# Moving twelve steps of expert rows forward: context steps beside three more jobs, gathered steps ahead of the build

### What does this kernel compute?

```python
q = (xb @ w_query).reshape(t, PEER_HEADS, 2, HALF_KEY)            # 8 heads
s = jnp.einsum('thik,hink->thin', q, sub_keys)
v_half, i_half = lax.top_k(s, TOPK)                               # 16 of 128, twice
cand = (v_half[:, :, 0, :, None] + v_half[:, :, 1, None, :]).reshape(t, PEER_HEADS, TOPK * TOPK)
top_v, top_pos = lax.top_k(cand, TOPK)
idx = jnp.take_along_axis(cand_idx, top_pos, axis=-1)
g = jax.nn.softmax(top_v, axis=-1)
act = jax.nn.gelu(jnp.einsum('thkd,td->thk', expert_u[idx], xb))
return jnp.einsum('thk,thkd->td', g * act, expert_v[idx])
```

### Which lines change?

FO1, GA0 and GA1 of the latents' tail get two context steps per tile instead of one: 24 instead of 12 in the three jobs. The heads of the whole tiles then have 16 context steps beside them instead of 28, and 32 apart steps instead of 24. APART_EARLY rises from 27 to 31, so that 63 apart steps stand ahead of the build instead of 51. Three searches of the gathered tiles move one head earlier, and one search that stood at step 66 (behind the build) stands at step 62 (ahead of it). The function that places ScalarE's gate work is adapted to the new counts.

```diff
-WITH = {"FO1": (1, 1, 1, 1), "GA0": (1, 1, 1, 1), "GA1": (1, 1, 1, 1), "Z0": (2, 2, 2, 2), "Z1": (2, 2, 2, 2),
+WITH = {"FO1": (2, 2, 2, 2), "GA0": (2, 2, 2, 2), "GA1": (2, 2, 2, 2), "Z0": (2, 2, 2, 2), "Z1": (2, 2, 2, 2),
         "Z2": (2, 2, 2, 2), "Z3": (2, 2, 2, 2), "GB0": (3, 3, 3, 3), "SO0": (2, 2, 2, 2), "SO1": (2, 2, 2, 2),
         "GB1": (3, 3, 3, 3), "SO2": (2, 2, 2, 2), "SO3": (2, 2, 2, 2), "WO0": (2, 2, 2, 2), "WO1": (2, 2, 2, 2)}
 TOPS_AT = {2: 2, 8: 3, 14: 4, 20: 5, 26: 6, 32: 7}
...
 ASTEPS = 2 * PICKS + APART_LEAD
-CTX_BESIDE = (5, 5, 5, 5, 4, 4, 0, 0)
-APART_BESIDE = (0, 0, 0, 0, 0, 8, 8, 8)
-APART_TOP_BESIDE = {3: 0, 5: 1, 7: 2}
-APART_TOP_AT = {16 * n - 14: n for n in range(3, 2 * PH)}
-APART_EARLY = 27
+CTX_BESIDE = (4, 4, 4, 4, 0, 0, 0, 0)
+APART_BESIDE = (0, 0, 0, 0, 8, 8, 8, 8)
+APART_TOP_BESIDE = {2: 0, 4: 1, 6: 2}
+APART_TOP_AT = {16 * n - (14 if n != 5 else 18): n for n in range(3, 2 * PH)}
+APART_EARLY = 31
...
         step = after_step(n)
-        if step < START_1:
+        if step + 8 < START_1:
             where = ("first", 54 + 4 * n)
         elif step < START_BETWEEN:
-            where = ("build", (step - START_1) * UNITS // sum(APART_BUILD))
+            where = ("build", max(0, step - START_1) * UNITS // sum(APART_BUILD))
```

### Where does the old version spend its time?

The page is one execution under the profiler, slowest core; times in us unless marked ns, Lnnn a source line. Parts: engine busy times, 40 slices in busy tenths (PEclk is TensorE's granted clock), DMA queues, the critical chain, the costliest instruction groups (busy, mean ns, idle before and its releaser), DMA issues.

```text
span 2781.8 us, 26766 instructions
## 1 busy us (share of the span) xinstructions
PE 2351.8 (85%) x8858; PEld 1474.3 (53%) x8858; DVE 1839.6 (66%) x3451; ACT 613.7 (22%) x1483; POOL 1153.3 (41%) x944
## 2 busy tenths in 40 slices
PE   6998888899999998999879999666999999999100
PEld 1354544544555544578468888554666666444000
DVE  0335767744100569787779997998677676567997
ACT  0113442522211113311222112473001111000010
POOL 0002312221000125776532235434577777576675
PEclk9899999999999999999989999888999999999655
DMA  7601110213284558999765688658999999999897
GB/s 272 218 31 37 47 38 30 68 38 126 75 280 166 177 198 301 381 380 395 267 257 190 239 313 323 244 182 301 399 404 400 393 397 366 399 395 395 304 384 281
DMA packets 236965, 701.59 MB, mean 252 GB/s; under 512 B 20912, under 2 KB 45616, under 8 KB 235568
## 3 DMA queue, kind: packets, MB, share of 16 engines
q0 software_dynamic: 112896, 411.09, 39.6%
q1 hardware_dynamic: 123232, 286.40, 28.4%
q10 hardware_dynamic: 720, 2.62, 0.2%
HBM read 686.93 MB, written 13.11 MB: 252 GB/s over the span
## 4 chain that ended last, share of the span: by engine, by line
DVE 28%; PE 27%; DMA 17%; POOL 15%; issue 9%; ACT 3%; DVEq 0%; SPq 0%; ACTq 0%; POOLq 0%
PE bank L877 11%; DMA arena<-in_peer_v,arena 9%; POOL arena L1637 7%; POOL arena L1645 6%; DVE arena L2017 4%; PE bank L731 4%; DMA arena<-in_peer_u,arena 3%; DVE arena L1995 3%; DVE arena L2164 2%; PE bank L772 2%; DVE arena L1803 2%; DMA arena<-in_w_ada 2%; PE bank L690 2%; DVE arena L1951 2%; DVE arena L1948 1%
## 5 line engine op out<-in xcount | busy, mean ns | idle before, releaser
L1637 POOL DMA_INDIRECT arena<-in_peer_u,arena x384 | 501.1, 1305 | 828.9 <-DVE arena L1995 468.9
L2017 DVE SCALAR_TENSOR_TENSOR arena<-arena 128x1024 f32<-128x1024 f32 x381 | 496.2, 1302 | 122.0 <-DMA arena<-in_peer_v,arena 110.7
L1995 DVE CUSTOM_DVE_ANT_0 arena<-arena 128x1024 f32<-128x1024 f32 x384 | 477.3, 1249 | 144.7 <-DMA arena<-in_peer_u,arena 141.5
L1645 POOL DMA_INDIRECT arena<-in_peer_v,arena x384 | 455.9, 1187 | 228.3 <-DVE arena L2017 116.3
L877 PE MATMUL bank<-arena 128*128 128x512 f32 (+1 forms) x1472 | 509.4, 508 | 15.4 <-DMA arena<-in_w_in 5.7
L1124 PE MATMUL bank<-arena 128*128 128x512 f32 x1024 | 452.7, 595 | 15.4 <-DMA arena<-in_peer_v 15.4
L1093 PE MATMUL bank<-arena 128*128 128x256 f32 x2048 | 452.9, 379 | 0.7 <-ACT arena L1474 0.7
L1093 PEld LDWEIGHTS bank<-arena 128*128 128x128 f32 x2048 | 389.0, 190 | 81.0 <-issue 30.6
L877 PEld LDWEIGHTS bank<-arena 128*128 128x128 f32 x1472 | 282.2, 193 | 238.2 <-issue 198.3
L1124 PEld LDWEIGHTS bank<-arena 128*128 128x128 f32 x1024 | 195.1, 191 | 234.8 <-issue 227.2
L731 PE MATMUL bank<-arena 128*128 128x512 f32 x384 | 181.9, 620 | 7.9 <-ACT arena L1188 6.5
(11 more groups left out here) (238 smaller groups left out, 2409.0 us busy)
## 6 DMA issues: line engine op xcount, KB each, us to landing
arena<-in_peer_ut SPq DMA_DIRECT2D x128, 512.0 KB
arena<-in_peer_v SPq DMA_DIRECT2D x128, 512.0 KB
arena<-in_w_in SPq DMA_DIRECT2D x22, 2048.0 KB
arena<-in_w_ada SPq DMA_DIRECT2D x12, 2048.0 KB
arena<-in_w_ssd_out SPq DMA_DIRECT2D x8, 2048.0 KB
arena<-in_w_query SPq DMA_DIRECT2D x8, 2048.0 KB
arena<-in_w_fourier SPq DMA_DIRECT2D x4, 2048.0 KB
arena<-in_w_out SPq DMA_DIRECT2D x4, 2048.0 KB
```

The source lines that it names most:

```text
L1637: nc.gpsimd.indirect_dma_start(rowbuf[slot], None, a["peer_u"], bass.IndirectOffsetOnAxis(ap=entries(IDX, k), axis=0)).then_inc(row_in[slo ...
L1645: nc.gpsimd.indirect_dma_start(rowbuf[slot], None, a["peer_v"], bass.IndirectOffsetOnAxis(ap=entries(IDX, k), axis=0)).then_inc(row_in[slo ...
L1995: V.tensor_tensor_reduce(out=rowbuf[slot], in0=rowbuf[slot], in1=h2c if item < PH else h2a[:, item // PH - 1, :], scale=1.0, scalar=0.0, o ...
L2017: STT(pv, rowbuf[slot], w, pv, ALU.mult, ALU.add).then_inc(s("vc_used"), 1)
```

### What were the times without the change?

| before | value |
|---|---|
| time, median of 3 runs | 2780.22 us (2779.99 to 2791.5) |
| the profiled execution's own time, its span | 2783.65 us, 2781.8 us |
| busy: TensorE, VectorE, GpSimd, ScalarE | 2351.8, 1839.6, 1153.3, 613.7 us |
| DMA | 701.59 MB, mean 252 GB/s |
| chain that ended last, by engine | VectorE 28%, TensorE 27%, DMA 17%, GpSimd 15%, issue 9% |

### Faster or slower?

Change in run time: +0.64%.

| | before | after |
|---|---|---|
| time, median of 9 runs each | 2781.51 us | 2799.4 us |
| ratio, 95% interval | | 1.0064, 1.0048 to 1.008 |
| span of the profiled execution | 2781.8 us | 2797.5 us |
| first one-hot operation of the build on VectorE (L2164) | 1772.1 us | 1836.9 us |
| from there to the end of the span | 1009.7 us | 960.6 us |

From the build's first operation to the end the change takes 49.1 us less, and ahead of it it loses 64.8 us.

The account below looks back on a forecast made before the run. The end was taken to be set by the row steps left after TensorE's last matmul. Terms: -33 (steps) + 14 (later build) + 2 (stall) - 3 (search) = -20 us, so 2760 us, range 2738 to 2784.

Parts of the forecast that it names:

- the build begins about 14 us later: Between context steps and build: one more search, 9.0 us, plus about 5 us idle for first scores, delays the build.
- The 5 us for the scores: Ahead of the build: lighter first steps leave VectorE idle about 5 us longer, waiting for the first scores.
- Twelve steps at 2.78 us, 33 us off: Last stretch, after TensorE's last matmul: twelve gathered steps moved ahead of the build all come out there, saving 33 us.
- the 3 us for the search: Behind the build: the search moved ahead of it gives back about 3 us, as rows wait for DMA there anyway.
- The three jobs (FO1, GA0, GA1) held the twelve context steps: Beside the three jobs: twelve context steps, about 37 us with two searches, fit in about 40 us of VectorE idle time.
- The 2 us of stall in the sum: Beside FO1, GA0 and GA1: a stall of up to 4 us was allowed for, entered as +2 us.
- VectorE's delay passes through to the build: At the build's start: TensorE already waits 14.3 us for the first one-hot, so VectorE's delay of about 14 us reaches it.
- The strongest way to the other side: Ahead of the build: slow v rows and the search delay it 35 us or more, 2784 us; with TensorE stalled, 2797.

### Why was the prediction wrong?

The prediction was 2760 us, range 2738 to 2784, most likely faster; measured were 2799.4 us, slower by 0.64%. The main cause: VectorE stood still for 71.9 us behind the latents' tail, waiting for the GELU of the context's last head, which ScalarE's program places behind the ninth half of the queries. Some 20 us of that it would have waited for its next input in any case, so about 52 us of it are loss. With this gate and those of the first two heads of the gathered tiles moved earlier on ScalarE and nothing else altered, the same change took 2750.91 us, ratio 0.9899 to the kernel before; and with only the context steps moved, every gate where it was, the wait was 72.2 us and the kernel took 2811.8 us.

- **The step that failed: "the build begins about 14 us later".** It was made of one search (9.0 us) and 5 us more idle time for the first scores, and put the wait for the gate at nothing, without a word on it. The step that weighs the eighth context head stood between the heads of the whole tiles before and stands ahead of the first search now, while the gate it needs stayed where it was in ScalarE's order. The build came 64.8 us later (1772.1 to 1836.9 us). The sum closes: waits for ScalarE grew from 15.0 + 6.4 to 71.9 + 12.7 us, which is 63.2 more, the search adds 9.0, the waits for rows shrank from 17.5 to 11.0, together 65.7. The 5 us for the scores were right: with the gate put in front, that wait was 19.9 us instead of 15.0.
- **The second gate was missed as well.** VectorE waited 12.7 us for the gate of the gathered tiles' first head. In the change this is a consequence of the first wait: VectorE's result of the context tile came late, ScalarE waited 30.8 us for it before a store, TensorE stalled 24.9 us, and the gate, which stands behind TensorE's 55th expert block, came 27 us later. With the first gate moved away alone that stall was gone, but VectorE came before the gate's own place, waited 34.3 us, and the kernel took 2771.04 us. The first fixed point in ScalarE's program hid the second.
- **"Twelve steps at 2.78 us, 33 us off" was mis-sized.** This was the gain of twelve gathered steps fewer behind the build. With the 3 us for the search it made 36 us; from the build's first operation to the end it became 49.1 us shorter. The additions left after TensorE's last matmul fell by 17, not 12 (82 to 65), in a stretch 51 us shorter (197 to 146), which is 3.0 us each. The other five were done earlier beside TensorE: 19 instead of 16 in the roughly 146 us from the build's first operation to the first product with the experts' v blocks, and 148 instead of 146 in the 670 us behind that. Why VectorE got further there is not shown. This error went in favour of the change, and the other, of 51 us (64.8 instead of 14), outweighed it.
- **The three jobs (FO1, GA0, GA1) held the twelve context steps, as forecast.** VectorE's 14.05 us of 25 became 19.22, TensorE stayed at 25.0, and the latents' query products began at 1408.2 us instead of 1409.4. The 2 us of stall in the sum did not appear.
- **That VectorE's delay passes through to the build was right.** TensorE waited 14.3 us for the first one-hot and waits 52.0 us now, though its own blocks had stalled 24.9 us.
- **The strongest way to the other side named the wrong cause.** It was that the twelve added v rows come as slowly as in the last stretch, for 2784 us, or 2797 with TensorE stalled beside the three jobs. That 2797 lies near the measured 2799.4 us is luck: VectorE's waits for rows ahead of the build fell from 17.5 to 11.0 us, and there was no stall beside the jobs. With the twelve gathered steps moved ahead of the build and the context steps left beside the heads, the kernel took 2779.37 us, ratio 0.9984 (0.9966 to 1.0003), so that part alone neither costs nor brings anything that can be measured.
- **What the sum was worth without the wait.** With both gates moved the kernel took 2750.91 us, where the sum had said 2760: the gain was there, behind a wait that the sum did not contain. That the two lie so near is in part luck: in its profiled execution the build began 19.7 us later than before instead of 14, and the rest was 52.4 us shorter instead of 36.

### What carries over to other kernels?

When steps move forward in one engine's fixed order, list for every moved step what it waits for, and look up where that producer stands in its own engine's order: an engine with most of its time idle (ScalarE was busy 22% of the span) can still be late, because its work sits behind something it must wait for. A producer that was "just in time" (here it waited 4.9 us for its input and nobody waited for it) is the place to look first. When one such wait is taken away, expect the next fixed point behind it, and compare the sum of the waits, not the one that was moved: what VectorE waited for ScalarE ahead of the build was 71.9 + 12.7 us with the change, then 34.3 + 19.9 + 5.0, then 19.4 + 6.0 + 5.1 us, and the build began at 1836.9, 1805.0 and 1791.8 us. A wait can also come back to the engine that caused it, by way of the engines that wait for its results.

### What did the runs show of the hardware?

A gate itself is cheap: from the table load at 1481.79 us to the GELU's start at 1484.69 it is 2.9 us, of which two table loads of 1.28 us are most. Its place cost VectorE a wait of 71.9 us. The Trainium skill (ScalarE: Activation LUTs, section What ACT_TABLE_LOAD costs) gives 1283 ns for one load, and the trace agrees. The same section of the Trainium skill adds a drain of about 1380 ns to each switch to another set of functions. The trace does not bear this out: the activation ahead of the load ends at 1481.77 us (1481.11 + 0.66), the load starts at 1481.79 and the next activation at 1483.08. From the end of one activation to the start of the other the switch took 1.31 us, so no drain is to be seen ahead of the load or behind it.
